# Quadrant inverse, the overflow step inside the experts' block, one block for the last norms, and constant products in the norms' waits

**Profile.** How to read it: one execution, slowest core, us unless ns; L and a number is a source line. 1 busy time by engine, 2 the same in 40 slices (tenths; PEclk the granted TensorE clock), 3 DMA queues, 4 the chain that set the end, 5 groups by cost and what they waited for, 6 DMA issues and landing times. The chain is left out here.

```text
span 2653.8 us, 44248 instructions
## 1 busy us (share of the span) xinstructions
PE 2447.3 (92%) x20113; PEld 1668.8 (63%) x20113; DVE 607.3 (23%) x1305; ACT 303.6 (11%) x609; POOL 144.7 (5%) x196
## 2 busy tenths in 40 slices
PE   7999989998999989999999999999769898589976
PEld 6677778886777754443535445353458786478865
DVE  1432310002432311010101101010143426333332
ACT  0222200000221111000000000000023112100000
POOL 1000000000000000000000000000040353000000
PEclk8999989998999979999999999999879557889988
DMA  7322524344222539999999999999532000423320
GB/s 277 127 80 67 195 72 173 129 159 162 95 80 80 190 136 341 389 384 376 410 370 411 370 391 394 372 412 370 209 87 97 0 1 9 187 70 130 137 83 16
DMA packets 165241, 533.56 MB, mean 201 GB/s; under 512 B 16028, under 2 KB 31295, under 8 KB 148671
## 3 DMA queue, kind: packets, MB, share of 16 engines
q1 hardware_dynamic: 158960, 529.86, 52.9%
q10 hardware_dynamic: 6094, 0.88, 0.2%
HBM read 529.67 MB, written 1.05 MB: 200 GB/s over the span
## 5 line engine op out<-in xcount | busy, mean ns | idle before, releaser
L182 PE MATMUL bank<-hT,ring 128*128 128x256 f32 x3280 | 745.5, 387 | 18.0 <-PEq L479 14.4
L182 PEld LDWEIGHTS bank<-hT,ring 128*128 128x128 f32 x3280 | 631.4, 194 | 118.6 <-issue 29.7
L182 PE MATMUL bank<-ring,moe_he 128*32 128x512 f32 (+1 forms) x6144 | 579.6, 539 | 0.4 <-DVE moe_he L1624 0.4
L182 PEld LDWEIGHTS bank<-ring,moe_he 128*32 128x32 f32 x6144 | 199.2, 110 | 375.8 <-issue 373.9
L182 PE MATMUL bank<-ring,moe_actT 128*32 128x256 f32 x5376 | 293.0, 379 | 0.0
L182 PEld LDWEIGHTS bank<-ring,moe_actT 128*32 128x32 f32 x5376 | 174.6, 110 | 117.2 <-issue 3.4
L1675 DVE TENSOR_TENSOR moe_act<-moe_silu,bank 128x512 f32<-128x512 f32 (+1 forms) x48 | 26.9, 617 | 540.6 <-PE bank L182 540.6
L182 PE MATMUL bank<-cffn_act,ring 128*128 128x256 f32 x352 | 79.7, 379 | 0.4 <-DVE cffn_act L1285 0.4
L182 PE MATMUL bank<-ffn_act,ring 128*128 128x256 f32 x352 | 79.4, 379 | 0.0
L182 PEld LDWEIGHTS bank<-cffn_act,ring 128*128 128x128 f32 x352 | 66.8, 190 | 9.8 <-DVE cffn_act L1285 0.8
L182 PEld LDWEIGHTS bank<-ffn_act,ring 128*128 128x128 f32 x352 | 66.9, 190 | 9.1
(11 more groups left out here) (617 smaller groups left out, 1999.1 us busy)
## 6 DMA issues: line engine op xcount, KB each, us to landing
ring<-in_moe_w_down SPq DMA_DIRECT2D x56, 2048.0 KB, 13.7
ring<-in_moe_w_gate SPq DMA_DIRECT2D x32, 2048.0 KB, 16.6
ring<-in_moe_w_up SPq DMA_DIRECT2D x32, 2048.0 KB, 10.6
ring<-in_w_in SPq DMA_DIRECT2D x29, 2048.0 KB, 8.4
ring<-in_moe_w_gate SPq DMA_DIRECT2D x32, 1536.0 KB, 7.9
ring<-in_moe_w_up SPq DMA_DIRECT2D x32, 1536.0 KB, 8.3
ring<-in_w_up SPq DMA_DIRECT2D x10, 2048.0 KB, 9.8
ring<-in_w_out SPq DMA_DIRECT2D x6, 2048.0 KB, 7.8
```

The source lines that it names most:

```text
L182: ins = pe.matmul(out, lhsT, rhs, start=start, stop=stop, **kw)
```

**Starting point.**

| what | before |
|---|---|
| median of 3 runs | 2658.7 us (2658.69 to 2658.9) |
| the profiled execution, and its span | 2656.14 us, 2653.8 us |
| TensorE matmul busy | 2447.3 us (92%) |
| VectorE, ScalarE, GpSimd busy | 607.3, 303.6, 144.7 us |
| mean granted TensorE clock | 0.928 |
| bytes read from HBM | 529.67 MB |

**Task.**

```python
def rms_norm(x, g):                       # every norm of both blocks
    y = x * lax.rsqrt(jnp.mean(x * x, axis=-1, keepdims=True) + NORM_EPS)
    return y * g

def one(args):                            # experts of the first block, 8 experts, top 2, D_FF_EXPERT = 3584
    xb, e = args
    return (jax.nn.silu(xb @ w_gate[e]) * (xb @ w_up[e])) @ w_down[e]
...
def step(S, inp):                         # rwkv7_mixer of the second block, 6 heads of 64, a scan over tokens
    r_t, d_t, k_t, v_t, kk_t, a_t = inp
    sa = jnp.einsum('bhij,bhj->bhi', S, -kk_t)
    S = S * d_t[:, :, None, :] + sa[..., None] * (kk_t * a_t)[:, :, None, :] + v_t[..., None] * k_t[:, :, None, :]
    return S, jnp.einsum('bhij,bhj->bhi', S, r_t)
...
    # the end of the second block
    h = h + rms_norm(mix, post_mix_norm[i])
    f = conv_ffn(rms_norm(h, pre_ffn_norm[i]), w_up[i], conv_w[i], conv_b[i], w_down[i])
    h = h + rms_norm(f, post_ffn_norm[i])
    e = rms_norm(p[i] @ w_ple[i], ple_norm[i])
    gate = jax.nn.sigmoid(h @ w_ple_gate[i])
    h = h + gate * e
return h
```

**Modification.** Seven things are done at once. `stay_awake` puts products of the identity with a constant into the norms' TensorE programs, before the sums, before the spread and after it; nobody reads them. The last expert's second wave has 11 blocks instead of 12; the left-out block becomes step 0 of the overflow loop, and the loop moves into the experts' block, its weights loaded once the last products are transposed. The two 64 x 64 quadrants of each matrix are stored compactly and multiplied separately. The slabs of the inverse lie elsewhere, and its level masks are multiplied in by GpSimd ahead of use. The number of slabs issued around the second block's norms is limited (`m.ahead`). The embedding input is loaded in an earlier norm. The last two norms, the embedding, the gate, the sigmoid and the output are joined in one block.

```diff
+def stay_awake(m, pe, n):
+    for _ in range(n):
+        pe.matmul(m.bank[5][:, 0:T], m.ident[:], m.quarter[:], start=True, stop=True)
...
 def rmsnorm(m, src, dst, name, l=0, tmp=None, add_to=None, tiles=KD, width=D, extra=None):
...
             def _(pe):
+                stay_awake(m, pe, 3)
                 pe.wait_ge(sq_ready.sem, 1)
...
+                stay_awake(m, pe, 3)
                 pe.wait_ge(wide_ready.sem, 1)
                 pe.matmul(m.bank[6][:, 0:T], m.ones[:], wide[:], start=True, stop=True).then_inc(spread.sem, 1)
+                if not extra:
+                    stay_awake(m, pe, 7)
...
+def waves(e):
+    return WAVES if e < N_EXPERTS - 1 else (WAVES[0], (16, 11))
...
         @block.sync
         def _(sp):
+            m.issue(sp, m.number[("2", "kv")])
+            m.clear_last(sp)
+            sp.wait_ge(at_ready.sem, half * N_EXPERTS)
+            sp.sem_inc(step_added.sem, 1)
+            with sp.Fori(0, count(sp)) as i:
...
+                sp.dma_start(x.wd, down[:, bass.ds(e, 1), bass.ds(f, 1), :].rearrange("p a b n -> p (a b n)")).then_inc(w_in.sem, 16)
+            m.issue(sp, m.ahead)
...
                     def blocks(n, bank0, lhsT, rhs, part):
                         w = 2 ** n
                         for i in range(12):
-                            x = rhs[:, i, :].rearrange("p (b u w) -> p b u w", u=2, w=w)[:, :, part, :]
-                            o = m.bank[bank0 + i // 6][:, i % 6 * 64:(i % 6 + 1) * 64].rearrange("p (b w) -> p b w", w=w)
-                            ins = pe.matmul(o, lhsT[:, i, :], x, start=True, stop=True)
+                            for c in range(2):
+                                x = rhs[R2[c], i, :].rearrange("p (b u w) -> p b u w", u=2, w=w)[:, :, part, :]
+                                o = m.bank[bank0 + c][R2[c], i * 32:(i + 1) * 32].rearrange("p (b w) -> p b w", w=w)
+                                ins = pe.matmul(o, lhsT[R2[c], i, :], x, start=True, stop=True)
                         return ins
...
                 def _(sp):
                     sp.dma_start(self.wglu, m.a["s5_w_glu_2"][0].rearrange("(k p) n -> p k n", p=P)).then_inc(m.load_in[3], 16)
+                    m.ahead = m.number[("2g", 0)] + 2
                     m.prefetch(sp)
...
+def load_ple(m, block):
+    @block.sync
+    def _(sp):
+        sp.dma_start(m.ple_in[:], m.a["p_2"][0, 0].rearrange("(t p) d -> p t d", p=P)).then_inc(m.load_in[4], 16)
...
+def last_norms(m):
...
+                pe.wait_ge(sq_ready.sem, 1)
+                sums(sq, 0, sum_ready)
+                pe.wait_ge(pT_in.sem, 1)
+                embed(0)
+                embed(1)
+                pe.wait_ge(wide_ready.sem, 1)
+                spread.on(pe.matmul(m.bank[6][:, 0:T], m.ones[:], w1[:], start=True, stop=True))
+                embed(2)
+                embed(3)
+                for k in range(4):
+                    pe.wait_ge(x_ready.sem, k + 1)
+                    for n in range(KD):
+                        gate(n, k)
+                    if k == 2:
+                        pe.wait_ge(sq_ready.sem, 2)
+                        sums(g, T // 4, sum_ready)
+                    if k == 3:
+                        pe.wait_ge(wide_ready.sem, 2)
+                        spread.on(pe.matmul(m.bank[5][:, 0:T], m.ones[:], w2[:], start=True, stop=True))
+                pe.wait_ge(x_ready.sem, KD)
+                for i, n in enumerate(ORDER):
+                    if n % 2:
+                        pe.wait_ge(sig_ready.sem, ORDER.index(n - 1) + 1)
+                    for k in range(4, KD):
+                        gate(n, k)
+                    if i >= 2:
+                        turn(ORDER[i - 2])
+                turn(ORDER[-2])
+                turn(ORDER[-1])
...
         if stop > 4:
+            m.ahead += 2
             rmsnorm(m, m.hT[:], None, "post_mix_norm_2", add_to=m.xT)
         if stop > 5:
+            m.ple_in = m.sb("ple_in", [P, TT, PLE])
             conv_ffn(m)
-            ple(m)
-        finish(m)
+            last_norms(m)
```

More of the change, by code:

```diff
@@ L1258, in conv_ffn @@
 def conv_ffn(m):
-    rmsnorm(m, m.xT[:], m.hT, "pre_ffn_norm_2")
+    m.ahead += 2
+    rmsnorm(m, m.xT[:], m.hT, "pre_ffn_norm_2", extra=load_ple)
+    m.ahead = 10 ** 6
     nf = D_FF // P
@@ L1305, in plan_experts @@
     for e in range(N_EXPERTS):
-        for w, (b0, nb) in enumerate(WAVES):
+        for w, (b0, nb) in enumerate(waves(e)):
             for key, name in (("eg", "moe_w_gate"), ("eu", "moe_w_up")):
@@ L1310, in plan_experts @@
                     m.add_slab((key, e, w, q), src.rearrange("(k p) n -> p k n", p=P), 2, nb * P)
[L1311 to L1314, removed]
+        for w, (b0, nb) in enumerate(waves(e)):
+            for q in range(0, nb, 4):
+                f, n = (b0 + q) * P, min(4, nb - q)
+                m.add_slab(("ed", e, w, q // 4), a["moe_w_down"][0, e, f:f + n * P, :].rearrange("(k p) n -> p k n", p=P), n, D)
 class Experts:
@@ L1476, in experts, with count @@
         rows_ready, rows_out, sp_ready, sp_out, vchain = m.signals(18)
+    w_in, some_ready, pair_ready, sig_ready, hid_ready, down_done, step_added, steps_ready = m.signals(8)
+    wg, wu = (buf[:].rearrange("p a b -> p (a b)")[:, 0:D].rearrange("p (k n) -> p k n", k=KD) for buf in (x.sg, x.act))
+    a = m.a
+    def count(eng):
+        eng.wait_ge(steps_ready.sem, 1)
+        return eng.value_load(x.steps[0:1, 3 * N_STEPS:3 * N_STEPS + 1], min_val=1, max_val=N_STEPS)
     half = GRP * 2
@@ L1584, in _ @@
             m.settle(pe, sc_ready)
+            with pe.Fori(0, count(pe)) as i:
+                pe.wait_ge(w_in.sem, i * 48 + 48)
+                for b, w in ((4, wg), (5, wu)):
+                    for k in range(KD):
+                        ins = pe.matmul(m.bank[b][:, 0:T], w[:, k, :], m.hT[:, k, :], start=k == 0, stop=k == KD - 1)
+                ins.then_inc(pair_ready.sem, 1)
+                pe.wait_ge(hid_ready.sem, i + 1)
+                for q in range(KD):
+                    ins = pe.matmul(m.bank[q // 2][:, (q % 2) * T:(q % 2 + 1) * T], x.wd[:, q * P:(q + 1) * P], x.hidden,
+                                    start=True, stop=True)
+                ins.then_inc(down_done.sem, 1)
         @block.scalar
@@ L1614, in _ @@
             act.activation(x.ye[:, 0:2, :], DN[0][:].rearrange("p (g n) -> p g n", g=2), ACT.Copy).then_inc(ye_ready.sem, 1)
+            with act.Fori(0, count(act)) as i:
+                act.wait_ge(pair_ready.sem, i + 1)
+                act.activation(x.most, m.bank[4][:, 0:T], ACT.Silu).then_inc(sig_ready.sem, 1)
         @block.vector
@@ L1691, in _ @@
             add(N_EXPERTS - 1)
[L1693 to L1748, removed]
@@ L1763, in _ @@
                                           m.bank[q][:].rearrange("p (c n) -> p c n", c=2), ALU.add)
-                ins.then_inc(added.sem, 1)
+                ins.then_inc(step_added.sem, 1)
+        @block.sync
+        def _(sp):
+            src = [a[f"moe_w_{n}"][0].rearrange("e (k p) (f n) -> p e f k n", p=P, n=P) for n in ("gate", "up")]
+            down = a["moe_w_down"][0].rearrange("e (f p) n -> p e f n", p=P)
+            m.issue(sp, m.number[("2", "kv")])
[3 more added lines that the diff above has]
+            with sp.Fori(0, count(sp)) as i:
+                e = sp.value_load(x.steps[0:1, bass.ds(i + N_STEPS, 1)], min_val=0, max_val=N_EXPERTS - 1)
+                f = sp.value_load(x.steps[0:1, bass.ds(i + 2 * N_STEPS, 1)], min_val=0, max_val=D_FFE // P - 1)
+                sp.wait_ge(step_added.sem, i + 1)
+                for to, w in ((wg, src[0]), (wu, src[1])):
+                    sp.dma_start(to, w[:, bass.ds(e, 1), bass.ds(f, 1), :, :].rearrange("p a b k n -> p (a b k) n"))\
+                        .then_inc(w_in.sem, 16)
+                sp.dma_start(x.wd, down[:, bass.ds(e, 1), bass.ds(f, 1), :].rearrange("p a b n -> p (a b n)")).then_inc(w_in.sem, 16)
+            m.issue(sp, m.ahead)
     m.end_block()
@@ L2041, in _ @@
                     blocks = self.blocks
[L2042 to L2053, removed]
+                    for r in (0, 64):
+                        h, c = slice(r, r + 64), slice(r, r + 64)
+                        g.tensor_tensor(self.strict[h, :], self.up[h, c], blocks[h, 6, c], ALU.mult)
+                        g.tensor_tensor(self.incl[h, :], self.upi[h, c], blocks[h, 6, c], ALU.mult)
+                        g.tensor_copy(self.unit[h, :], blocks[h, 0, c])
+                        k.step(g.tensor_tensor(self.levels[h], blocks[h, 1:7, c], blocks[h, 0:6, c], ALU.subtract))
+                        k.step(g.tensor_tensor(self.low0[h, :], self.levels[h, 0, :], self.low[h, c], ALU.mult))
+                        up = self.up[h, c].rearrange("p (a n) -> p a n", a=1).broadcast_to([64, 6, 64])
+                        k.step(g.tensor_tensor(self.levels[h], self.levels[h], up, ALU.mult))
+                        g.tensor_scalar(self.low0[h, :], self.low0[h, :], -1.0, None, ALU.mult)
```

(188 more changed lines are left out.)

127 lines of the change are left out of this document (61 added, 66 removed).

**Predicted.** In the touched stretches TensorE was taken to work in a poor form or wait, weight loads filling it only in the expert stage. Terms of 45, 17, 13, 33 and 12 us sum to 120 off 2658.7: 2540 us, range 2508 to 2575.

**After the run.** The edit saved 4.4% of the run time.

The changed kernel takes 2540.3 us, median of 4 runs (2539.47 to 2541.89), against 2658.7 before: a ratio of 0.9557, 95% interval [0.9541, 0.9574]. The profiled execution has a span of 2537.6 us, 116.2 less than before.

The account below looks back on a forecast made before the run.

Parts of the forecast that it names:

- Inverse: Fourteen passes over the pair blocks: quadrants run beside each other, 2 us a pass against 5.36; 45 us with shorter masks.
- Overflow step and the left-out block: Overflow step's weights arrive under the last contraction, a block boundary goes, its work replaces one of 224 blocks: 17 us.
- Slab issue ahead of the post-mixing norm: Before the post-mixing norm ScalarE idles 15.53 us while the load queue issues slabs; limiting the issue saves 13 us.
- Tail: From the square at 2568.95 to the end: overlapping norms, embedding, gate and output leaves about 52 of 85 us, 33 less.
- Constant products: Over eight norms, with the next stage's start: constant products hold TensorE's clock, so sums run faster; 12 us.
- The way to the other side: Quadrants serialise, half-clock constants lie on each norm's path, late slabs stall the second block: 2670 us; slower given 0.02.

**Why the prediction came out, and where it was wrong.**

The kernel was predicted at 2540 us, with a range of 2508 to 2575, and measured at 2540.3. The main cause of the 118 us is that the passes of the inverse (the levels that invert the triangular matrices) run their two quadrants beside each other and that the tail's norms, embedding, gate and output overlap: 40.3 and 36.7 us by the stages of the two traces, 77 of their 116. With the quadrants put one after the other the kernel took 2570.0 us, 29.8 more; with the tail in separate blocks again it took 2578.1, 37.8 more. That the total came out so close is luck in part: all five terms were off, by -4.7, +1.5, +2.3, +3.7 and -8 to -10 us, and the errors cancelled in part.

- **Inverse, 45 us forecast, 40.3 measured.** The mechanism was right: quadrants run beside each other. The pass was mis-sized, 2 us forecast and 2.77 measured, against 5.36 before; the same 48 records in sequence take 4.93. The estimate started from 48 records on all four quadrants in 1.56 us and took something off for the half columns of a pass, which uses two quadrants. In the trace after, a record lasts 292 ns with 32 columns and 315 with 64, so half the columns saved little, while the 48 records of a pass overlap 5.1 deep (48 x 292 ns in 2.77 us) against 9.7 deep on four quadrants (48 x 315 ns in 1.56). Fourteen passes give 14 x 2.59 = 36.3 us. The start gave 6.3 more (18.6 us from the first products to the first pass before, 12.2 after), and about 2 us went to waits elsewhere in the stage. The order of the products is shown to hold 29.8 us of it; the rest, smaller products and the shorter start, no run takes apart. The Trainium skill's page "TensorEngine Tiling (Array Packing)", section "Key Properties", says that different tiles of the array can load weights and multiply in parallel; this case's trace agrees, with 2.77 against 4.93 us for the same products in two orders.
- **Overflow step and the left-out block, 17 us forecast, 18.5 measured.** 14.2 us are the step, about 4.4 the block (the experts' stage took 947.4 us before and 943.0 with the block left out and no constants). With the step's loads put back behind the last scatter, TensorE waited 10.10 us and the first half of its products took 6.41 us again; the kernel lost 10.2 us. The Trainium skill's page "DMA: Bandwidth & Descriptors", section "Rules for kernel authors", says to issue a transfer early and wait for it late, so that the fixed setup cost overlaps with computing; the trace agrees, with a wait of 1.13 us instead of 12.83 when the loads are issued from 1852.13 to 1866.37 us and the last contraction begins at 1866.05.
- **Slab issue ahead of the post-mixing norm, 13 us forecast, 15.3 measured.** With the limit on the slabs taken off, ScalarE's 15.15 us came back and the kernel took 2554.7 us. The prediction kept back 2.5 of the 15.53 us without a reason. The four slabs that were moved into the next two norms took the queue 0.37 to 0.57 us each there, and those norms did not get longer.
- **Tail, 33 us forecast, 36.7 measured.** 52 us were expected to be left, 48.2 were. The gate's products began 12.0 us behind the square instead of 38.2, as the first of them need only the tiles of the stream that are ready. Why the forecast was 3.7 us short is not shown: it gave no parts for the 52 us.
- **Constant products, 12 us forecast, 2 to 4 us measured.** This is the step that failed: that the constant products hold the clock over all eight norms and into the next stage. Without them the kernel took 2544.6 us, 4.3 us more by the medians and about 2 by the ratios. In one pair of traces the stages with norms were 8.6 us longer without them and the scan 3.1 us shorter; that too is under 12. The rows show where the forecast gain was missing. Two norms had less to gain: in the trace before, the sums of the first FFN's norm took 1.41 us and those of the experts' norm 1.10, against 1.93 to 1.94 in the other six. In four norms the six records ahead of the sums ran at half the pace, 2.9 us instead of 1.5 (granted clock 0.50 to 0.61 over three of these stretches). In three of these the sums behind them then took 1.10, 1.38 and 1.19 us, in the fourth 1.94 as before. And in three of the four the constants outlasted ScalarE's square of 1.91 us, so that the sums began about 0.9 us later than they could. So it went in the final norm (timeline after; its square ran from 1901.11 to 1903.02):

```profile
1901.13 2.90 PE L475 MATMUL bank<-quarter,ident 128*128 128x256 f32 x6 [2.84 <-PEq L1503]
...
1903.96 1.19 PE L182 MATMUL bank<-ring,ones 128*32 128x64 f32 x64
```

The post-mixing norm leaves TensorE idle for 4.28 us while VectorE scales and adds, and the norm behind it gains nothing in its sums (timeline after):

```profile
2235.91 1.10 PE L182 MATMUL bank<-norm_sq,ones 128*32 128x64 f32 x64 [0.41 <-ACT norm_sq L488]
...
2246.58 2.90 PE L475 MATMUL bank<-quarter,ident 128*128 128x256 f32 x6 [4.28 <-PEq L485]
...
2249.41 1.94 PE L182 MATMUL bank<-norm_sq,ones 128*32 128x64 f32 x64
...
2253.20 0.59 PE L502 MATMUL bank<-norm_wide,ones 128*128 128x256 f32 x2
```

There the clock is back only at the spread; in other executions with the same constants these sums took 1.10 to 1.94 us. In the final norm, whose wait for the root is longer, the spread is slow as before, and the fourteen records behind it take 4.36 us, past VectorE's 3.22 us of scaling (timeline after):

```profile
1911.08 1.22 PE L1898 MATMUL bank<-norm_wide,ones 128*128 128x256 f32 x2 [4.43 <-DVE norm_wide L1787]
...
1912.09 4.36 PE L475 MATMUL bank<-quarter,ident 128*128 128x256 f32 x14
...
1912.41 3.22 DVE L1919 SCALAR_TENSOR_TENSOR xT<-xT,param,bank 128x256 f32<-128x256 f32 x8 [1.39 <-PE bank L1898]
```

Which of the constants bring the few us is not settled. With only the products behind the spread taken out the kernel took 2545.6 us, as slow by the medians as without any; but its runs spread from 2540.8 to 2548.4, and the post-mixing norm took 12.6 us there, as with all constants, against 13.9 with none.

- **The way to the other side (2670 us).** It needed the two quadrants to run in sequence, the constants at half clock to lie on each norm's path and the slabs to come late. Sequence alone would have cost 29.8 us and left the kernel at 2570.0, far faster than before. Constants at half clock did lie on the path of three norms, for about 0.9 us each. No slab came late: in the second block of the trace after, no wait of TensorE ended with a load.

**What to carry to other kernels.**

Independent products on different quadrants of TensorE should be issued alternating, not one quadrant after the other: the same products took 2.77 instead of 4.93 us. Where all engines stand at a block's end and no engine is busy, look at the queue that issues loads, and give each block only the loads that the next one needs. Price an overlap by the stage's own waits, and size a clock term by what the slow records cost in rows, stage by stage, rather than by the number of waits.

**What the runs showed of the hardware that was not expected.**

The granted clock can stay low while TensorE shows no idle time. Windows of the trace before, then after: length, busy us and records of PE, PEld, DVE, ACT, POOL, granted clock, DMA share, GB/s.

```profile
2100.00:2110.00 10.00, 10.00 (x42) 8.51 (x41) 3.89 (x12) 1.52 (x7) 0.00 (x0) 0.50 0.01 2
2120.00:2130.00 10.00, 10.00 (x40) 8.29 (x39) 2.73 (x6) 1.39 (x5) 0.74 (x1) 0.50 0.00 0
```

```profile
2060.00:2080.00 20.00, 19.74 (x196) 14.89 (x193) 8.04 (x19) 3.84 (x12) 18.15 (x21) 0.50 0.00 1
2080.00:2100.00 20.00, 19.61 (x218) 15.34 (x217) 8.70 (x20) 5.23 (x17) 14.76 (x18) 0.50 0.01 2
```

The passes of the inverse ran at 0.50 in both kernels, so their gain is not one of clock. The scan behind it took 83.1 to 83.6 us in some executions and 80.5 to 80.6 in others, with and without constants; in the shorter one looked at, the granted clock was 1.00 from 22 us behind the scan's start (window 2170 to 2180 without constants), against 0.83 at that place in the longer one (2165 to 2175 after the change). So some 3 us of this kernel go with the time at which the clock returns, about as much as the constants are worth; what decides that time is not shown. And issuing a 2 MB slab took the queue from 1.1 us (the first two) to 5.3 us (the sixth in a row), with the limit on the slabs taken off; spread over the next norms, the last four took 0.4 to 0.6 us each.
